# Reordering the first block, and the A products among the softmax steps, of a hybrid decoder layer

**Trace summary.** How to read it: one execution, slowest core, us unless ns; L and a number is a source line. 1 busy time by engine, 2 the same in 40 slices (tenths; PEclk the granted TensorE clock), 3 DMA queues, 4 the chain that set the end, 5 groups by cost and what they waited for, 6 DMA issues and landing times.

```text
span 414.6 us, 7329 instructions; the slowest of 8 cores (405.5 to 414.6 us)
## 1 busy us (share of the span) xinstructions
PE 336.2 (81%) x2418; PEld 166.9 (40%) x2418; DVE 241.4 (58%) x466; ACT 162.6 (39%) x350; POOL 97.1 (23%) x183
## 2 busy tenths in 40 slices
PE   0399617598999977498999999899999994799980
PEld 0244203244564832143554444345544441255430
DVE  2822333487997710237989760588997301798872
ACT  3624102683323432049516234683424102961331
POOL 6413700102213714400110136312002160001021
PEclk9999875879999998598999999999999997999997
DMA  7999999599582583996410037996000099300013
GB/s 221 293 310 254 212 251 216 141 149 278 203 145 76 103 211 75 204 298 157 102 53 2 2 56 168 246 281 162 0 2 0 27 285 278 123 2 1 2 51 152
DMA packets 20596, 60.02 MB, mean 145 GB/s; under 512 B 3280, under 2 KB 4192, under 8 KB 20544
## 3 DMA queue, kind: packets, MB, share of 16 engines
q1 hardware_dynamic: 11232, 38.31, 29.6%
q0 software_dynamic: 8464, 20.55, 26.2%
q10 hardware_dynamic: 864, 0.69, 0.6%
HBM read 57.18 MB, written 12.34 MB: 168 GB/s over the span
## 4 chain that ended last, share of the span: by engine, by line
PE 45%; DVE 16%; DMA 15%; issue 12%; POOL 4%; ACT 4%; ACTq 1%; SPq 1%; DVEq 1%; POOLq 0%
PE pb L377 23%; PE pb L462 11%; DMA stg<-w_mem 5%; DMA stg<-w_in 4%; DMA stg<-xs 3%; DMA u<-uds 3%; PE pb L386 2%; ACT p L734 2%; PE pb L406 2%; PE pb L474 2%; DVE sza L1003 2%; POOL u L1311 1%; POOL u L1307 1%; DVE p L967 1%; DVE acc L998 1%
## 5 line engine op out<-in xcount | busy, mean ns | idle before, releaser
L377 PE MATMUL pb<-hT,win 128*128 128x512 bf16 x800 | 188.1, 394 | 11.2 <-DVE stg L1060 5.7
L377 PEld LDWEIGHTS pb<-hT,win 128*128 128x128 bf16 x800 | 78.8, 101 | 109.5 <-issue 28.1
L462 PE MATMUL pb<-wout,u 128*128 128x512 bf16 x256 | 57.1, 379 | 2.5 <-DVE u L1007 1.2
L768 ACT ACTIVATE yq<-stg 128x1024 bf16<-128x1024 f32 x17 | 18.0, 1057 | 73.5 <-DVE stg L1060 73.5
L1060 DVE TENSOR_TENSOR stg<-stg,pb 128x512 f32<-128x512 f32 x34 | 22.6, 684 | 27.7 <-DMA stg<-xs 17.8
L462 PEld LDWEIGHTS pb<-wout,u 128*128 128x128 bf16 x256 | 24.7, 98 | 32.8 <-issue 4.9
L734 ACT ACTIVATE p<-pb,nmx 128x256 bf16<-128x256 f32 x64 | 30.2, 523 | 0.9 <-DVE nmx L958 0.8
L1271 POOL TENSOR_SCALAR rs<-ss 128x1 f32<-128x1 f32 x17 | 5.0, 297 | 103.7 <-ACT yq L768 102.2
L658 ACT ACTIVATE xh<-xpr 128x1024 bf16<-128x1024 f32 x17 | 18.0, 1063 | 28.1 <-DMA xpr<-xs 13.2
L1051 DVE SCALAR_TENSOR_TENSOR stg<-stg,rs,gfin 128x1024 f32<-128x1024 f32 (+1 forms) x18 | 21.9, 1224 | 10.8 <-POOL rs L1274 10.6
L1311 POOL DMA_DIRECT2D u<-ud x48 | 26.6, 562 | 4.6 <-DMA ud<-ubuf 4.4
(11 more groups left out here) (147 smaller groups left out, 419.3 us busy)
## 6 DMA issues: line engine op xcount, KB each, us to landing
stg<-xp SPq DMA_DIRECT2D x16, 512.0 KB, 8.3
yp<-stg SPq DMA_DIRECT2D x15, 512.0 KB, 9.3
xpr<-xp SPq DMA_DIRECT2D x14, 512.0 KB, 6.2
stg<-w_in SPq DMA_DIRECT2D x13, 512.0 KB, 14.8
u<-ud POOLq DMA_DIRECT2D x36, 135.0 KB, 5.2
win<-w_in POOLq DMA_DIRECT2D x3, 1024.0 KB, 20.6
stg<-w_mem SPq DMA_DIRECT2D x4, 512.0 KB, 19.8
wout<-w_out POOLq DMA_DIRECT2D x1, 2048.0 KB, 20.5
```

Of the source, the lines that this page charges most:

```text
L377: i = pe.matmul(p[:], lhsT=win[:, c, k, :], rhs=hT[b % 2][:, k, :], start=(k == 0), stop=(k == 7))
L462: i = pe.matmul(banks[t, half][:], lhsT=o[:, k, t * 128:(t + 1) * 128], rhs=wout[:, k, half * 512:(half + 1) * 512], start=(k == 0), stop= ...
```

**Timings so far.**

| | us |
|---|---|
| median of 3 runs | 416.15 (415.94 to 416.39) |
| profiled execution, its own time | 416.2 |
| span of the slowest core in that execution (cores: 405.5 to 414.6) | 414.6 |
| TensorE busy | 336.2 (81%) |
| VectorE busy | 241.4 (58%) |
| ScalarE busy | 162.6 (39%) |
| GpSimd busy | 97.1 (23%) |

**Task.**

```python
h = rmsnorm(x, g_norm)                      # x: 2048 x 1024 prompt rows per core, 128 sample rows
bg, cg, v, za, ab, gb, zb, q, zx = split(h @ w_in)   # A and B: 384 channels, q and zx: 256
out_a = bg * (causal_dwconv3(cg * v) + b_conv_a) * silu(za)
u = ab * sigmoid(gb)
out_b = silu(layernorm(causal_dwconv31(u) + b_conv_b)) * silu(zb)
k, v = rmsnorm(mem) @ w_mk, rmsnorm(mem) @ w_mv      # 256 memory tokens, 4 heads x 64
out_x = softmax(q @ k.T / 8) @ v * silu(zx)          # the sample uses cached k, v and conv states
y = rmsnorm(x + concat(out_a, out_b, out_x) @ w_out, g_final)
```

**Modification.** In block 0 the sample's rows are loaded and normed ahead of the memory's, and the sample's first three banks of products stand ahead of the memory's products; its other banks stand ahead of the output product. The first two products of block 0 are done in halves of 256 columns, so that two transposed tiles are enough to begin. The twelve later weight chunks and w_out are issued after the f32 chunks have landed. The sample's convolution history arrives already laid out, u of the sample is made in block 0, its windows are issued from SyncE's queue, as are the windows of blocks 1 to 3, and the sample's convolution and norm stand later in block 1. In every block the first A products stand between the scores and the transposed attention weights, VectorE's order follows, and the last block's output product is done tile by tile for its last two tiles. The layer norm's factors are spread over the partitions by a transpose of a broadcast column in place of a matmul with the identity. The sample's buffers move to free memory. Work for the reference is otherwise the same.

```diff
-PREP = [("p", 0, t) for t in range(4)] + [("m", 0, 0), ("m", 0, 1), ("s", 0, 0)]
+PREP = [("p", 0, t) for t in range(4)] + [("s", 0, 0), ("m", 0, 0), ("m", 0, 1)]
...
-NEXT = [PREP[6:11], PREP[11:15], PREP[15:19], []]
+NEXT = [PREP[7:11], PREP[11:15], PREP[15:19], []]
...
+        def u_out(e, on, b, j):
+            if b == S:
+                on.wait_ge(v_s, DVE_S["glu"])
+                e.dma_start(out=uds_v[:, j, :], in_=ubuf_s[:, j, :]).then_inc(d_uw[j], 16)
+            else:
+                on.wait_ge(v_glu, by3(b, j))
+                e.dma_start(out=ud_v[:, j, 30 + 512 * b:30 + 512 * b + 512], in_=ubuf[:, j, :]).then_inc((d_uw if b else d_uw0)[j], 16)
+
+        def u_in(e, on, b):
+            n = {0: 1, S: 1, 1: 2, 2: 3, 3: 4}[b]
+            if b == S:
+                on.wait_ge(*full("out", 0, 3, 1))
+            elif b:
+                on.wait_ge(*full("out", b - 1, 3, 1))
+            if b == 1:
+                on.wait_ge(*full("s_conv"))
+                on.wait_ge(d_uw0[2], 16)
+            for j in range(3):
+                on.wait_ge((d_uw0 if b == 0 else d_uw)[j], 16 * n)
+                for t in range(4):
+                    q = slice(32 * t, 32 * t + 32)
+                    if b == S:
+                        src = uds[128 * j:128 * j + 128, t:t + 608].rearrange("(g c) w -> c g w", c=32)
+                        e.dma_start(out=u4_s[q, j, :, 0:608], in_=src).then_inc(d_u4[j], 16)
+                    else:
+                        w = 540 - (t == 3)
+                        src = ud[128 * j:128 * j + 128, 512 * b + t:512 * b + t + w].rearrange("(g c) w -> c g w", c=32)
+                        e.dma_start(out=u4[q, j, :, 0:w], in_=src).then_inc((d_u4 if b else d_u40)[j], 16)
...
-            def project(b, g, j):
-                p = free_bank(on, g, b, j)
+            def project(b, g, j, cols=slice(0, 512)):
+
+                p = free_bank(on, g, b, j) if cols.start == 0 else bank_of(g, b, j)
                 c = CH[g, j]
-                on.wait_ge(v_ht, NP["p", b, 3] + 1)
+                on.wait_ge(v_ht, NP["p", b, cols.stop // 128 - 1] + 1)
                 if c < 13:
                     on.wait_ge(*w_cast(NW["w", c]))
                 else:
                     on.wait_ge(d_wa[(c - 13) // 4], 16)
                 for k in range(8):
-                    i = pe.matmul(p[:], lhsT=win[:, c, k, :], rhs=hT[b % 2][:, k, :], start=(k == 0), stop=(k == 7))
-                fills(i, g, b, j)
+                    i = pe.matmul(p[:, cols], lhsT=win[:, c, k, :], rhs=hT[b % 2][:, k, cols], start=(k == 0), stop=(k == 7))
+                if cols.stop == 512:
+                    fills(i, g, b, j)
...
-                        i = pe.matmul(p[:, t * 128:(t + 1) * 128], lhsT=lnt[:, t, col:col + 1].to_broadcast([128, 128]), rhs=idf[:],
-                                      start=True, stop=True)
+                        i = pe.transpose(out=p[:, t * 128:(t + 1) * 128], in_=lnt[:, t, col:col + 1].to_broadcast([128, 128]), identity=idf[:])
...
-            on.wait_ge(d_idf, 16)
-            on.wait_ge(d_cst, 16)
             for b in range(4):
                 g0 = GROUP.get(b)
                 nxt = NEXT[b]
-                project(b, "gb", 0)
-                project(b, "ab", 0)
+                if b == 0:
+
+                    project(b, "gb", 0, slice(0, 256))
+                    project(b, "ab", 0, slice(0, 256))
+                    on.wait_ge(d_idf, 16)
+                    on.wait_ge(d_cst, 16)
+                    project(b, "gb", 0, slice(256, 512))
+                    project(b, "ab", 0, slice(256, 512))
+                else:
+                    project(b, "gb", 0)
+                    project(b, "ab", 0)
                 project(b, "gb", 1)
                 project(b, "ab", 1)
                 if b - 1 in GROUP:
                     heads_s(GROUP[b - 1] + 1)
                 project(b, "gb", 2)
-                if b == 1:
-                    conv_s()
                 project(b, "ab", 2)
                 if b == 3:
                     out_proj(S, (0,))
                 project(b, "q", 0)
                 project(b, "q", 1)
                 if b == 1:
-                    ln_stats_s()
+                    conv_s()
                 project(b, "zx", 0)
                 project(b, "zx", 1)
+                if b == 0:
+                    transposes("s", 0, 0)
+                if b == 1:
+                    ln_stats_s()
                 project(b, "zb", 0)
+                if b == 0:
+                    transposes("m", 0, 0)
+                project(b, "zb", 1)
                 if b == 1:
                     ln_spread_s()
-                project(b, "zb", 1)
                 project(b, "zb", 2)
                 if b == 0:
-                    for t in range(2):
-                        transposes("m", 0, t)
+                    transposes("m", 0, 1)
+                    for key, chunks in S_BANKS[:3]:
+                        project_s(key, chunks)
                     memory_kv()
                 if g0 is not None:
                     scores_s(g0)
@@ -590,31 +645,31 @@
                 conv(b, 0)
                 scores(b, 1)
                 conv(b, 1)
+                project(b, "cg", 0)
                 turn_p(b, 0)
                 scores(b, 2)
                 if g0 is not None:
                     turn_p_s(g0)
                 conv(b, 2)
+                project(b, "v", 0)
                 turn_p(b, 1)
                 scores(b, 3)
                 if nxt:
                     transposes(*nxt[0])
-                project(b, "cg", 0)
-                project(b, "v", 0)
+                project(b, "za", 0)
                 if g0 is not None:
                     weighted_s(g0)
                 turn_p(b, 2)
-                project(b, "za", 0)
                 project(b, "bg", 0)
+                ln_stats(b)
+                if g0 is not None:
+                    heads_s(g0)
+                project(b, "cg", 1)
                 turn_p(b, 3)
-                ln_stats(b)
-                if g0 is not None:
-                    heads_s(g0)
                 if nxt:
                     transposes(*nxt[1])
-                project(b, "cg", 1)
+                project(b, "v", 1)
                 weighted(b)
-                project(b, "v", 1)
                 project(b, "za", 1)
                 project(b, "bg", 1)
                 ln_spread(b)
@@ -626,20 +681,21 @@
                 project(b, "v", 2)
                 project(b, "za", 2)
                 project(b, "bg", 2)
-                for k in nxt[3:]:
-                    transposes(*k)
-                if b == 0:
-                    for key, chunks in S_BANKS[:2]:
+                if nxt:
+                    transposes(*nxt[3])
+                if b == 0:
+                    for key, chunks in S_BANKS[3:]:
                         project_s(key, chunks)
                 out_proj(b, (0, 1))
                 if g0 is not None:
                     turn_p_s(g0 + 1)
-                out_proj(b, (2, 3))
+                if b == 3:
+                    out_proj(b, (2,))
+                    out_proj(b, (3,))
...
+                    scale_x("s", 0, 0)
                     cast_w(11)
-                for k in PREP[4:6] if b == 0 else nxt[:2]:
-                    scale_x(*k)
+                    scale_x("m", 0, 0)
+                    cast_w(12)
+                    copy_h("s", 0, 0)
+                    scale_x("m", 0, 1)
+                    cast_w(13)
+                    copy_h("m", 0, 0)
+                    cast_w(14)
+                    copy_h("m", 0, 1)
+                    glu_s()
+                    cast_w(15)
+                    cast_w(16)
...
                 norm_p(b, 0)
                 y_bf16(b, 0)
+                if b == 0:
+                    scale_x(*nxt[1])
                 score_max(b, 2)
+                turned_p(b, 0)
                 norm_p(b, 1)
                 if g0 is not None:
                     turned_p_s(g0)
-                turned_p(b, 0)
                 y_bf16(b, 1)
-                if b == 0:
-                    scale_x(*nxt[1])
+                conv_a_in(b, 0)
                 score_max(b, 3)
+                turned_p(b, 1)
                 norm_p(b, 2)
-                turned_p(b, 1)
-                y_bf16(b, 2)
-                norm_p(b, 3)
-                if g0 is not None:
-                    mask_o_s(g0)
                 if nxt:
                     copy_h(*nxt[0])
-                    scale_x(*nxt[2])
+                y_bf16(b, 2)
+                if g0 is not None:
+                    mask_o_s(g0)
                 turned_p(b, 2)
+                norm_p(b, 3)
                 conv_a(b, 0)
-                turned_p(b, 3)
                 on.wait_ge(*full("lnst", b))
                 if b:
                     on.wait_ge(*full("lnm", b - 1))
                 ln_var(lnt, v_lnvar, bank_of("lnst", b)[:, 0:8].rearrange("p (t w) -> p t w", w=2))
+                turned_p(b, 3)
```

(138 more changed lines are left out.)

138 lines of the change are left out of this document (49 added, 89 removed).

**Effect.** The kernel now needs 9.2% less time.

The kernel after takes 377.44 us (376.53 to 378.50, 4 runs) where the one before, on the same chip, took 416.04 us: ratio 0.9076, 95% interval 0.9048 to 0.9104, 38.6 us less. The forecast was 390 us with 380 to 403.

What follows compares the result with a forecast made beforehand. TensorE was taken to bound the kernel outside the first block, busy 336 of 414.6 us. Savings of 10 + 10 + 4 + 2 + 4 + 4 = 34 us, less some 8 us of new waits, gave 390 us, range 380 to 403.

Steps and rivals of the forecast that it cites:

- The wait of 11.7 us before the memory products: Block 0, before the memory products: earlier memory rows and weights, with 80 small sample products ahead, were to save 10 us.
- The sample's two waits, 11.1 us: Sample's convolution (2.5 us) and statistics (8.6 us): moving both behind two to four more products was to save 10 us.
- The clock: TensorE, granted 0.74 of its clock from 60 to 80 us: fewer pauses were to give back 4 us by estimate.
- A products between the softmax steps: At the transposed attention weights, 10.9 us of waiting: A products placed there were to fill perhaps 4 us.
- Spreading by a transpose: Layer norm factors, 1.95 us in each of four blocks: half of that by transpose, 4 us saved with the sample's.
- Half products: Start of block 0, where the first matmul waits 13.3 us: half products were to gain 2 us after it.
- Some 8 us were to return as new waits: VectorE's same work on the softmax path, and deferred weights, residual rows and u windows queued behind others: 8 us lost.
- The queue on SyncE that I feared: Stores, windows, x loads share SyncE's queue: 10 us lost per later block, block 0's gains 26, total 420; slower: chance 0.05.

**Why the time fell by 38.6 us, and where the prediction was wrong.**

The main cause is the order of entries in engines that run them in order: fewer of them stand at an entry whose turn has not come while work that TensorE needs is queued behind it. In two places runs show this, and there the stretches of TensorE's timeline got 20.5 us shorter in all.

- In the first half of block 1, where the sample's convolution and norm are, TensorE had waited 11.1 us and lost more to the clock: it fell from 38.4 to 25.0 us. In the new kernel the old places of the sample's steps alone cost 8.8 us, the window reads on GpSimd alone 16.4 us, and both 24.7 us. That is more than the 13.4 us gained here, so it shows the two causes and is no share of the 38.6 us.
- In the first half of block 3, which fell from 33.5 to 26.4 us, a store that waited for the last u had held SyncE's queue: moving that one entry in the old kernel gave 9.7 us (ratio 0.9782, 0.9733 to 0.9831).

Two smaller parts are known less well. Block 0 ends 11.4 us sooner. Of the sample's 200 small products, 152 had stood behind its output product, where nothing was waited for, and took 8.65 us there; now 80 stand ahead of the memory products and 120 ahead of the output product. With the 80 behind the memory products the kernel took 4.1 us more; the other 7 us no run takes apart. The tail behind the last matmul gives 4.0 us, most of it from GpSimd's shorter end.

- *The wait of 11.7 us before the memory products was to shrink by 10 us, as weights come sooner and small products fill it.* The size is about that of block 0's gain, which is luck, as the step failed. TensorE's waiting up to the memory products fell from 33.2 to 27.7 us in the median of the cores, and they start 1.6 us sooner, where 10 us less waiting and the 4.6 us of small products would have made it about 5.4. The first transpose of x starts about 5 us sooner (9.0 us in the median, 14.1 before), which no run explains and no term of the sum foresaw, so nearly all of the 11.7 us wait only moved. GpSimd stood at window reads, waiting for a write to land until 44.6 us, and VectorE waited for its root with the casts behind it, so TensorE waited 7.9 us elsewhere. With the root put first, the memory products began 5 us sooner, but a weight chunk then made TensorE wait 9.5 us on the slowest core, and the kernel was no faster (ratio 0.9149 to the kernel before, and 0.9076 without that exchange). The engines for transfers are busy at 0.95 and more from 20 us to the memory products, before and after.
- *The sample's two waits, 11.1 us, were to give 10 us.* They are gone and the mechanism was right in half: it was not only the places. I missed that GpSimd's twelve reads stood ahead of a root that the statistics needed. The measured 13.4 us also hold the part of the clock.
- *The clock was to give 4 us in all.* The term was too small by half. TensorE's busy time fell by 11.5 us in the median of the cores (331.6 to 320.1); without the 3.6 us that the spreads save (0.91 us in four blocks), about 8 us are left for the clock. With the window reads back on GpSimd, sixteen matmuls took 6.22 us after a wait of 5.9 us, and 3.61 us in the new kernel, where no wait stood before them. The Trainium skill, in "TensorE: Matmul & The Clock Gate", Part 1, says that the array gets 1.2 GHz when it has been idle and 2.4 GHz when busy; by that rule each removed wait is worth more than its length, and the trace agrees: 389 against 226 ns for each.
- *A products between the softmax steps were to fill 4 us.* Right in size. The waits for transposed attention weights fell from 10.9 to 6.2 us. Blocks 1 to 3 are 1.5 to 2.7 us shorter there, of which 0.9 us is the spread, and 1.1 us is given back at the output product, where TensorE now waits for out_a (1.7 us each in blocks 1 and 2). No run has this order alone.
- *Spreading by a transpose was to give 4 us.* Right: 1.95 us became 1.04 us in each block, 3.6 us, with the sample's a little more.
- *Half products were to gain 2 us after the first matmul.* Not told apart: the group of first products starts at 18.4 us and not at 20.9, but weights make TensorE wait 4.0 us behind it, as they did before (3.9).
- *The tail was not in the sum.* It gained 4 us: 11.5 us from the last matmul to the end became 7.5. The order of tiles explains 0.7 us of it on the slowest cores (the last norm ends 5.4 us after the last matmul before, 4.7 us after). The other 3.3 us lie behind the last norm. There GpSimd's closing DRAIN instruction, which took 7.95 us before, ended the program 3.9 us after the last store had landed; after, with 30 transfers issued by GpSimd in place of 89, it takes 3.12 us and is over before that store lands. With the window reads put back on GpSimd (78 issues) it took 7.04 us, and the tail 10.2 us.
- *Block 3 was not in the sum at all.* This is the largest term left out, 7.1 us in the medians and 9.7 us with that one store moved in the old kernel. The page before has it: 5.7 us of idle time ahead of L377, ended by L1060, the residual sum. The diff moves the store out of the way, and I read it as bookkeeping.
- *Some 8 us were to return as new waits, which took the forecast from 382 to 390 us.* This is the step that failed most. The forecast was 12.6 us too high, and 8 of them are this term; the other 4.6 are a sum that left out block 3 and the tail, 11.1 us together, and had the wait before the memory products too large. The queue on SyncE that I feared was the cure: its twelve reads take 5.5 us to issue, as in GpSimd 6.5 us, but nothing that TensorE needs soon stands behind them. The Trainium skill, in "DMA: Bandwidth & Descriptors", section on SWDGE, HWDGE and iDMA, says that a transfer issued by GpSimd has its descriptors computed by GpSimd's own core, and one issued by SyncE by hardware. The trace shows the first half of it as busy time of GpSimd, 97.1 us before and 64.1 us after. The new waits that did come are about 1 us in each block.

**What to carry to other kernels.**

Read a wait back past the engine named, to the entry at which that engine's own queue stood: a root of 0.75 us behind twelve reads cost most of the 12 us that one half block lost, and a small store at the end of a loop body 9.7 us. A diff line that moves one queue entry deserves a term in the sum as much as a new instruction; look on the waits page for the idle time that it could end. Where the transfer engines are busy throughout a stretch, as in block 0 here, an exchange that removes one wait can bring up another (7.9 us became 2.8, and 9.5 us came), and other work put into the stretch gained 4.1 us. Read the tail to its last record: transfers issued by GpSimd cost time again at the program's end.

**What was not expected of the hardware.**

- Twelve window reads are little cheaper to issue on SyncE: 5.5 us there and 6.5 us on GpSimd. What differs more is what stands behind them.
- GpSimd's closing DRAIN took 3.12 us after 30 transfers issued by it, 7.04 us after 78 and 7.95 us after 89, about 0.08 us for each. In the kernel before this set the end of the program, 3.9 us after the last store had landed.
- Putting two delays back added within the noise (8.8 and 16.4 alone, 24.7 together), although most of both lies in the first half of block 1; each wait also lowered the clock of what followed. Over that half block it was granted at 1.00 in the new kernel, 0.90 with the sample's old places, 0.87 with the reads on GpSimd and 0.77 with both.
